# Rotation tables in two buffers, reordered queues in the S5 stage, and one block for the branch stage and the tail

## The chip, the cores and the metric

One core of one Trainium2 chip runs the whole program. The metric is the time of one execution in device microseconds (us), lower is better. The core has five instruction queues that run side by side and meet only at semaphores: PE (TensorE, matrix products), DVE (VectorE), ACT (ScalarE), POOL (GpSimd) and SP (SyncE, which here only issues transfers). Within one queue, instructions start in the order in which they are written; an instruction whose wait isn't met holds everything behind it in that queue.

## The reference, cut to what matters

One layer of a network with two parallel branches over 1024 latent tokens and 256 prompt tokens of 1024 channels. The part that the change touches is the S5 branch (64 groups of 16 channels, 64 complex states, both directions), and the matrix products behind it:

```python
_, hs = lax.associative_scan(_scan_combine, (a_seq, bu), reverse=reverse, axis=1)
y = (jnp.einsum('blgn,gpn->blgp', jnp.real(hs), c_re.astype(f32))
     - jnp.einsum('blgn,gpn->blgp', jnp.imag(hs), c_im.astype(f32)))
...
y_s = jax.nn.gelu((y_f + y_r + s5_d[l].astype(f32) * ug).reshape(bsz, n_tok, S5_W))
y_s = y_s * jax.nn.sigmoid(y_s @ w_glu[l].astype(f32) + b_glu[l].astype(f32))
y_b = y_s @ w_br_b[l].astype(f32)
merged = jax.nn.sigmoid(gate_a) * y_a + jax.nn.sigmoid(gate_b) * y_b
out = merged @ w_out[l].astype(f32)
```

Then follow the second norm, the gated MLP and the final norm.

## The kernel before, in words

The program is a row of stages: input and modulation, the DeltaNet heads, S5, branches, tail. Every large product is split into three bf16 products; a weight tile of 128 columns is loaded by SP (`load_tile`, L159 and L160), its high part copied by ACT (`split_high`, L166), its low part subtracted by POOL (`split_low`, L171), and multiplied by PE (L182). The next tile of the same slot can be loaded only after the low part of the one before.

**The S5 stage** (`phase_s5`) handles the 64 groups in 16 blocks b of four groups. The sequence of a chunked scan is turned into a real scan by rotating with tables of cosines and sines. Each engine has a list written out by hand, and each block's steps in it are these:

- POOL: `first_angles(b+1)` and six calls of `double(n)` fill the rotation tables `rot_cos`, `rot_sin` of the next block; `low_parts(g)` does the low part of a weight tile wherever a tile has ended.
- ACT: `positions(b+1)` copies the rotation tables into the tables by position (ten copies, L2363 to L2372), `decays(b+1)` scales the scan's factors (L2380), `read_y(b)` takes the block's outputs out of PSUM (L2410), `second_outputs(b+1)` (L2397, L2398) and `rows(b+1)` (L2404, the Toeplitz rows out of PSUM) prepare the next block's weights, `weights(b+1)` reads the transposed input tables (L2389 to L2391), and `store_chunks(g)` (L2346, then a DMA from ACT's queue, then `split_high`) finishes chunks of the fill.
- PE: `kernel_rows(b)` (L2283 to L2285), `turn_weights(b+1)` (eight transposes, L2259), `chunk_inputs(b, d)` for the forward and the backward direction (L2269), `outputs(b)` (L2298 to L2302). Between them stands `fill(g)` (L2249), four gaps per block of the remaining products of the gate and branch weights, 28 equal units of 256 columns each (gaps 35 to 37 are empty, and some before and behind are short).
- DVE: `input_tables`, two `scan`s (L2479 to L2497), `output_tables`.
- SP: `store_y(b)`, `toeplitz(b)` (eight transfers that wait for `rows(b)`, L2130), `next_weights(g)` (loads a weight tile once the low part of an earlier one is done), and behind `next_weights(4b+1)` the eight transfers `load_u(b+1)` (L2123) that `chunk_inputs(b+1, 0)` waits for.

`kernel_rows` and `turn_weights` use the same PSUM banks: `turn_weights(b+1)` waits until ACT's `rows(b)` has read them (`s.ks`), and `kernel_rows(b+1)` until `read_y(b)` has (`s.yread`). A weight tile ends in gap 4b+4 of blocks 0, 1 and 2, in gap 4b+1 of blocks 4 to 7, and in gap 4b+2 or 4b+3 of later ones. In the gaps 4b+4 of blocks 0 to 5 and 10 to 12 a chunk ends.

**The branch stage and the tail** (`phase_branches`, `phase_tail`) each have a block of queues of their own, with a meeting of all engines between them. The last tile of the branch products gives the eighth part of `merged`, whose low part (L2714) is the last thing of the branch block; the tail begins with four pairs of tiles of the output product on `ys`, which is read in eight parts of 128 channels.

Of the kernel before, what the change touches and what calls it, by code (L numbers as in the profile page):

```python
# [19 lines left out]
P = 128  # L20
# [27 lines left out]
L5 = 8  # L48
# [1705 lines left out]
def phase_s5(K):  # L1754
# [7 lines left out]
    with ExitStack() as st:  # L1762
# [276 lines left out]
        nat_c, nat_s = f("rot_cos", [P, 2, GB, NE]), f("rot_sin", [P, 2, GB, NE])  # L2039
# [74 lines left out]
        with nc.Block() as block:  # L2114
# [67 lines left out]
            def _(pool):  # L2182
# [23 lines left out]
                for n in (1, 2, 4, 8, 16, 32):  # L2206
                    double(n)
                pool.drain().then_inc(s.tables, 1)
                low_parts(0)
                for b in range(NB):  # L2210
                    more = b + 1 < NB
                    if more:
                        first_angles(b + 1)
                        for n in (1, 2, 4, 8):
                            double(n)
                    low_parts(4 * b + 1)
                    if more:
                        for n in (16, 32):
                            double(n)
                        pool.drain().then_inc(s.tables, 1)  # L2220
# [4 lines left out]
            def _(pe):  # L2225
# [107 lines left out]
            def _(act):  # L2333
# [24 lines left out]
                def positions(b):  # L2358
                    far, near, prompt = slice(0, MID5), slice(MID5, NC5_S + 1), slice(PROMPT5, POS5)
# [174 lines left out]
def phase_branches(K, x, ys, ys2):  # L2534
# [7 lines left out]
    with ExitStack() as st:  # L2542
        out = [K.ps(f"b_out{s}", [P, 1536], st) for s in range(2)]
# [16 lines left out]
        with K.nc.Block() as block:  # L2560
            @block.sync
            def _(sync):
                def load_slice(k):
                    if k >= 2:
                        sync.wait_ge(s_g, k - 1)
                    for dst, src in ((y, K.scratch_y), (u, K.scratch_u)):
                        sync.dma_start(dst[k % 2], src[k]).then_inc(s_in[k % 2], 16)

                def load_parts(j):
                    if j >= 2:  # L2570
                        sync.wait_ge(s_mlo, j - 1)
                    elif j:
                        sync.wait_ge(s_lo, KT)
                    else:
                        wait_tile(K, sync, qa, 1)
                    for i in range(3):
                        sync.dma_start(parts(j)[:, i, :], K.scratch_g[(0, 2 * KT, KT)[i] + j]).then_inc(s_parts[j % 2], 16)

                for k in range(3):
                    load_slice(k)  # L2580
                load_pair(K, sync, q0, "glu", 0)
                for k in range(3, KT):
                    load_slice(k)
                for slot in range(2):
                    sync.wait_ge(K.tile_read[slot], qa + 2)
                    sync.dma_start(K.scratch_g[3 * KT - 2 + slot], late[slot]).then_inc(s_late_out, 16)
                load_parts(0)
                load_pair(K, sync, q0 + 1, "glu", 1)
                sync.wait_ge(s_late_out, 32)
                sync.wait_ge(s_slo, KT)  # L2590
                sync.dma_start(x[:, :, :], K.scratch_x).then_inc(s_x, 16)
                for j in range(2, KT // 2):
                    load_pair(K, sync, q0 + j, "glu", j)
                load_pair(K, sync, q1, "branch_b", 0)
                load_parts(1)
                load_pair(K, sync, q1 + 1, "branch_b", 1)
                load_parts(2)
                load_parts(3)
                load_pair(K, sync, q1 + 2, "branch_b", 2)
                load_parts(4)  # L2600
                load_parts(5)
                load_pair(K, sync, q1 + 3, "branch_b", 3)
                load_parts(6)
                load_parts(7)
                load_pair(K, sync, q1 + 4, "out", 0)

            @block.gpsimd
            def _(pool):
                for j in range(KT // 2):
                    low_pair(K, pool, q0 + j, "glu")  # L2610
                for j in range(KT):
                    split_low(K, pool, q1 + j // 2, j % 2)
                    if j < GATE_J0:
                        pool.wait_ge(s_sa, j + 1)
                    pool.wait_ge(s_parts[j % 2], 48 * (j // 2 + 1))
                    pool.tensor_tensor(parts(j)[:, 0, :], parts(j)[:, 0, :], parts(j)[:, 1, :], ALU.mult).then_inc(s_ga, 1)
                low_pair(K, pool, q1 + 4, "out")

            @block.tensor
            def _(pe):  # L2620
                for slot in range(2):
                    multiply_tile(K, pe, qa, slot, out[slot], K.hn)
                for first, end in ((0, 3), (3, 4), (4, 5), (5, 6), (6, 7), (7, 8)):
                    pe.wait_ge(s_slo, end)
                    for slot in range(2):
                        if first == 0:
                            pe.wait_ge(K.w_low, 2 * q0 + slot + 3)
                            pe.wait_ge(K.tile_read[slot], q0 + 1)
                        multiply_part(K, pe, slot, out[slot], ys, 9 * first, 9 * (end - first))
                for j in range(1, KT // 2):  # L2630
                    for slot in range(2):
                        multiply_tile(K, pe, q0 + j, slot, out[slot], ys)
                for j in range(KT):
                    if j == 0:
                        pe.wait_ge(s_lo, KT)
                    multiply_tile(K, pe, q1 + j // 2, j % 2, out[j % 2], ys2)

            @block.scalar
            def _(act):
                for k in range(KT):  # L2640
                    act.wait_ge(s_v, k + 1)
                    if k >= 2:
                        act.wait_ge(s_slo, k - 1)
                    for t0, c0, n in PARTS5:
                        i = act.activation(g[k % 2][:, t0:t0 + n * L5].rearrange("p (c t) -> p t c", t=L5), y[k % 2][:, :, c0:c0 + n], ACT.Gelu_apprx_tanh)
                    i.then_inc(s_g, 1)
                    act.wait_ge(s_g, k + 1)
                    act.activation(ys[:, 0, k, :], g[k % 2], ACT.Copy).then_inc(s_shi, 1)
                    if k in (2, 4):
                        slot = k // 2 - 1  # L2650
                        wait_tile(K, act, qa, slot)
                        act.activation(late[slot], out[slot][:, 0:T], ACT.Copy).then_inc(K.tile_read[slot], 1)
                        split_high(K, act, q0, slot)
                for k in range(KT):
                    q, slot = q0 + k // 2, k % 2
                    if k >= 2:
                        act.wait_ge(s_y, k - 1)
                    wait_tile(K, act, q, slot)
                    act.activation(sg[slot], out[slot][:, 0:T], ACT.Sigmoid, bias=K.b_glu[:, k:k + 1]).then_inc(K.tile_read[slot], 1)
                    split_high(K, act, q + 1, slot)  # L2660
                    act.wait_ge(s_y, k + 1)
                    act.activation(ys2[:, 0, k, :], yy[slot], ACT.Copy).then_inc(s_hi, 1)
                def gates(j):
                    act.wait_ge(s_parts[j % 2], 48 * (j // 2 + 1))
                    act.activation(parts(j)[:, 0, :], parts(j)[:, 0, :], ACT.Sigmoid).then_inc(s_sa, 1)
                    act.activation(parts(j)[:, 2, :], parts(j)[:, 2, :], ACT.Sigmoid).then_inc(s_sb, 1)

                gates(0)
                for j in range(KT):
                    split_high(K, act, q1 + j // 2 + 1, j % 2)  # L2670
                    act.wait_ge(s_mg, j + 1)
# [638 lines left out]
```

## Time and profile before

| | us |
|---|---|
| median of 3 runs | 3110.75 (3104.74 to 3111.46) |
| the profiled execution's own time | 3109.15 |
| its span | 3107.4 |
| PE busy / DVE / ACT / POOL | 2758.5 / 1495.4 / 1105.8 / 1307.4 |

The S5 block loop stands from about 1383 to 1838 us of the span, the branch stage from 1846 to 2109, the tail behind it. In a row of the timeline stand start, duration, engine, line, operation, the tiles written and read, and how many instructions are merged; in square brackets the engine's idle time just before and what ended it.

### The profile page before, as it was taken

Reading aid. Unit: us, or ns where it says so; the run is one execution under the profiler, and the core shown is the slowest. Engines: PE = TensorE matmul, PEld = TensorE weight load, DVE = VectorE, ACT = ScalarE, POOL = GpSimd, SP = SyncE. Lnnn points to the kernel's source line nnn. Section 1 sums busy time; section 2 is a strip of 40 time slices with the busy share of each in tenths; the row PEclk is TensorE's granted clock in tenths of the full one; section 3 lists DMA queues with packets and bytes.
Section 4 is the critical chain, followed back from the end, with each engine's and each line's share of the span. In section 5 each row is a group of like instructions: output and inputs, shape, how many; then the busy total and the mean of one; then the engine's idle time right before and its main releaser. Section 6 shows DMA issues by size and latency. Waiting matters only on the chain. (4 is left out here: it accounts for less than half of the span.)

```text
span 3107.4 us, 54034 instructions
## 1 busy us (share of the span) xinstructions
PE 2758.5 (89%) x22266; PEld 1835.8 (59%) x22481; DVE 1495.4 (48%) x2080; ACT 1105.8 (36%) x1844; POOL 1307.4 (42%) x1413
## 2 busy tenths in 40 slices
PE   5667999989999987978889988998779999999996
PEld 2235667757667665546667754454357657756754
DVE  4235555646556544668778944341463213311322
ACT  4123343443434424325455535221443213311322
POOL 1126343433533341156887812242476226514621
PEclk8787988989999898989999989999889999999998
DMA  7422122121221220522224336251011111111111
GB/s 289 166 73 74 32 82 74 47 78 57 73 77 45 71 91 27 140 65 61 73 73 130 77 95 231 70 183 41 14 42 49 47 33 50 41 55 42 42 41 69
DMA packets 244006, 242.21 MB, mean 78 GB/s; under 512 B 26221, under 2 KB 215966, under 8 KB 240438
## 3 DMA queue, kind: packets, MB, share of 16 engines
q1 hardware_dynamic: 231526, 208.63, 22.1%
q10 hardware_dynamic: 10656, 19.70, 1.8%
q0 software_dynamic: 1584, 10.49, 0.9%
q8 instruction: 174, 2.85, 0.4%
q14 instruction: 66, 0.54, 0.1%
HBM read 191.12 MB, written 43.45 MB: 75 GB/s over the span
## 5 line engine op out<-in xcount | busy, mean ns | idle before, releaser
L1078 PE MATMUL bank<-hn,w_pair 128*128 128x512 bf16 (+1 forms) x2794 | 576.5, 358 | 33.0 <-issue 10.2
L171 POOL TENSOR_TENSOR w_pair<-w_raw,w_pair 128x1024 bf16<-128x1024 f32 (+1 forms) x112 | 251.9, 2249 | 740.5 <-ACT w_pair L166 738.9
L1078 PEld LDWEIGHTS bank<-hn,w_pair 128*128 128x128 bf16 x2880 | 289.5, 101 | 256.0 <-issue 59.1
L182 PE MATMUL t_bank<-ys,w_pair 128*128 128x512 bf16 (+1 forms) x2114 | 393.9, 345 | 10.9 <-PEq L2560 8.4
L2936 PE MATMUL t_bank<-hn,w_pair 128*128 128x320 bf16 x2112 | 301.5, 305 | 33.0 <-DVE hn L3181 31.8
L182 PEld LDWEIGHTS t_bank<-ys,w_pair 128*128 128x128 bf16 x2160 | 212.6, 98 | 187.5 <-issue 13.4
L2936 PEld LDWEIGHTS t_bank<-hn,w_pair 128*128 128x128 bf16 x2112 | 209.3, 100 | 121.9 <-DVE hn L3181 25.1
L166 ACT ACTIVATE w_pair<-w_raw 128x1024 bf16<-128x1024 f32 (+1 forms) x112 | 116.6, 1041 | 380.3 <-PE t_bank L182 254.7
L182 PE MATMUL b_out<-ys,w_pair 128*128 128x512 bf16 (+1 forms) x1129 | 211.3, 347 | 16.4 <-POOL w_pair L171 8.7
L2249 PE MATMUL s_banks<-hn,w_pair 128*128 128x512 bf16 (+1 forms) x971 | 188.2, 347 | 7.0 <-PEq L1810 4.9
L182 PEld LDWEIGHTS b_out<-ys,w_pair 128*128 128x128 bf16 x1152 | 113.6, 99 | 114.1 <-POOL w_pair L171 9.5
L2723 DVE SCALAR_TENSOR_TENSOR merged<-t_bank,mod,merged 128x1024 f32<-128x1024 f32 (+3 forms) x48 | 40.2, 879 | 272.1 <-PE t_bank L182 272.1
L2249 PEld LDWEIGHTS s_banks<-hn,w_pair 128*128 128x128 bf16 x1008 | 98.4, 99 | 86.6 <-issue 7.5
L2936 PE MATMUL t_bank<-ys,t_op 128*128 128x320 bf16 x1056 | 147.0, 299 | 0.5 <-issue 0.5
L2936 PEld LDWEIGHTS t_bank<-ys,t_op 128*128 128x128 bf16 x1056 | 103.3, 98 | 40.8 <-issue 0.8
L182 PE MATMUL s_bank<-hn,w_pair 128*128 128x512 bf16 (+1 forms) x563 | 109.2, 348 | 9.5 <-PEq L152 8.9
L1401 ACT ACTIVATE u<-bank 128x128 f32<-128x128 f32 x80 | 22.0, 276 | 246.4 <-PE bank L1156 246.2
L993 POOL TENSOR_TENSOR at<-at,cum 128x1280 f32<-128x1280 f32 x16 | 37.2, 2325 | 162.6 <-DMA at<-scratch_cum 162.6
L2269 PE MATMUL s_banks<-u_block,w 128*128 128x161 f32 x512 | 84.5, 322 | 21.6 <-issue 17.0
L3212 DVE TENSOR_TENSOR t_norm<-t_norm,t_bank 128x640 f32<-128x640 f32 x22 | 18.1, 821 | 176.8 <-PE t_bank L2936 176.8
L1620 DVE SCALAR_TENSOR_TENSOR state<-state,carry,bank 128x128 f32<-128x128 f32 x128 | 38.6, 345 | 129.8 <-PE bank L1165 129.5
L1322 ACT ACTIVATE raw<-bank 128x512 f32<-128x512 f32 (+1 forms) x72 | 37.6, 524 | 166.1 <-PE bank L1078 166.1
(457 smaller groups left out, 5378.1 us busy)
## 6 DMA issues: line engine op xcount, KB each, us to landing
w_raw<-in_w_in SPq DMA_DIRECT2D x56, 512.0 KB, 3.9
w_ada_rows<-in_w_ada SPq DMA_DIRECT2D x24, 1024.0 KB, 5.2
w_raw<-in_w_gu SPq DMA_DIRECT2D x44, 512.0 KB, 4.5
hn<-scratch_g SPq DMA_DIRECT2D x24, 640.0 KB, 5.9
mat<-scratch_cum SPq DMA_DIRECT2D x16, 640.0 KB, 4.9
at<-scratch_cum SPq DMA_DIRECT2D x16, 640.0 KB, 5.6
qg<-scratch_cum SPq DMA_DIRECT2D x16, 640.0 KB, 8.2
w_raw<-in_w_down SPq DMA_DIRECT2D x16, 512.0 KB, 3.9
```

The costliest lines, as they stand in the source:

```text
L166: act.activation(K.w_pair[:, slot, 0, 0:kt, :], K.w_raw[:, slot, 0:kt, :], ACT.Copy).then_inc(K.w_high, 1)
L171: pool.tensor_tensor(K.w_pair[:, slot, 1, 0:kt, :], K.w_raw[:, slot, 0:kt, :], K.w_pair[:, slot, 0, 0:kt, :], ALU.subtract).then_inc(K.w_l ...
L182: mm = pe.matmul(out[:, c0:c0 + cn], K.w_pair[:, slot, w, k, :], x[:, a, k, c0:c0 + cn], start=i < 3, stop=i >= 9 * kt - 3)
L993: pool.tensor_tensor(at[:, d], at[:, d], per_tok(K.cum[:, d, n, :], NB), ALU.subtract)
L1078: mm = pe.matmul(bank[:, 6 + n % 2, 0:cn], K.w_pair[:, slot, w, k, :], K.hn[:, a, k, c0:c0 + cn], start=i == 0, stop=i == 23)
L1322: act.activation(out, bank[:, 6 + i % 2, 0:cn], func).then_inc(s.chunk_read, 1)
L1401: act.activation(u[:, c, :], bank[:, c, C:2 * C], ACT.Copy, scale=bp[:, h % 2, 1, t:t + 1] if d else 1.0).then_inc(s.u, 1)
L1620: dve.scalar_tensor_tensor(out=sv, in0=sv, scalar=K.carry[:, d, h, t:t + 1], in1=b, op0=ALU.mult, op1=ALU.add).then_inc(s.state, 1)
L2249: mm = pe.matmul(out, K.w_pair[:, slot, wv, k, :], K.hn[:, a, k, c0:c0 + cn], start=i == 0, stop=i == 3 * KT - 1)
L2269: mm = pe.matmul(out[:, g, 0:NC5], lhs[:, b % 2, d, g, :], u[:, b % 2, g, :], start=True, stop=True)
L2723: i = dve.scalar_tensor_tensor(out=v, in0=out[:, a:a + n], scalar=K.mod[:, bass.ds(j + gate * KT, 1), c:c + 1].rearrange("p o c -> p (o c) ...
L2936: mm = pe.matmul(o[:, h, :], op(i, w)[:, k * P:(k + 1) * P], comb(i, a, k)[:, h * N320:(h + 1) * N320], start=begin and k == 0 and n == 0, ...
```

## The change

In the S5 stage the rotation tables get a second buffer, so that `first_angles(b)` waits for `positions(b-2)` rather than `positions(b-1)`. On PE `turn_weights(b+1)` and `chunk_inputs(b, 1)` are moved ahead of `fill(4b+1)`, and on ACT `weights(b+1)` ahead of `store_chunks(4b+1)`. On ACT `read_y(b)` is moved ahead of `decays(b+1)`. The branch stage and the tail share one block and one PSUM tensor; the output product's first pair of tiles is written out in front of the loop: seven of eight parts of both tiles once seven parts of `merged` are there, and then the eighth of both. Lines that only change their indentation are left out here.

```diff
-        nat_c, nat_s = f("rot_cos", [P, 2, GB, NE]), f("rot_sin", [P, 2, GB, NE])
+        nat_c2, nat_s2 = f("rot_cos", [P, 2, 2, GB, NE]), f("rot_sin", [P, 2, 2, GB, NE])
...
                 def first_angles(b):
-                    if b:
-                        pool.wait_ge(s.pos, b)
+                    nat_c, nat_s = nat_c2[:, b % 2], nat_s2[:, b % 2]
+                    if b >= 2:
+                        pool.wait_ge(s.pos, b - 1)
...
-                def double(n):
-                    tc, ts = nat_c, nat_s
+                def double(b, n):
+                    tc, ts = nat_c2[:, b % 2], nat_s2[:, b % 2]
...
                 for b in range(NB):
-                    fill(4 * b + 1)
                     if b < NB - 1:
                         turn_weights(b + 1)
                     chunk_inputs(b, 1)
+                    fill(4 * b + 1)
                     fill(4 * b + 2)
...
                 for b in range(NB):
-                    store_chunks(4 * b + 1)
                     if b < NB - 1:
                         weights(b + 1)
+                    store_chunks(4 * b + 1)
                     store_chunks(4 * b + 2)
                     store_chunks(4 * b + 3)
                     if b < NB - 1:
                         positions(b + 1)
+                    read_y(b)
+                    if b < NB - 1:
                         decays(b + 1)
-                    read_y(b)
                     store_chunks(4 * b + 4)
...
-def phase_branches(K, x, ys, ys2):
+def phase_branches(K, block, bank, x, ys, ys2):
...
-        out = [K.ps(f"b_out{s}", [P, 1536], st) for s in range(2)]
+        out = [bank[:, 3 * s:3 * s + 3, :].rearrange("p b c -> p (b c)") for s in range(2)]
...
-                with pe.Fori(0, KT // 2) as j:
+            for slot in range(2):
+                pe.wait_ge(K.w_low, 2 * q0 + slot + 3)
+                pe.wait_ge(K.tile_read[slot], q0 + 1)
+                pe.wait_ge(K.merged_low, KT - 1)
+                multiply_part(K, pe, slot, out[slot], ys, 0, 9 * (KT - 1))
+            pe.wait_ge(K.merged_low, KT)
+            for slot in range(2):
+                multiply_part(K, pe, slot, out[slot], ys, 9 * (KT - 1), 9)
+            with pe.Fori(1, KT // 2) as j:
...
-            phase_branches(K, mg, ys, ys2)
-            phase_tail(K, mg, ys, ys2)
+            bank = K.ps("t_bank", [P, 8, 512], st)
+            with nc.Block() as block:
+                phase_branches(K, block, bank, mg, ys, ys2)
+                phase_tail(K, block, bank, mg, ys, ys2)
```

## Rows read from the trace of the kernel before

**Rows 1.** Windows, blocks 0 to 14 of the S5 loop: sum and mean of a block.

```profile
sum 424.00, PE 376.58 PEld 287.65 DVE 344.80 ACT 212.85 POOL 332.99; mean PE 25.11 PEld 19.18 DVE 22.99 ACT 14.19 POOL 22.20
```

**Rows 2.** Waits, 1400 to 1806 us: total us, times, longest.

```profile
POOL rot_cos L2190 <- ACT pos_sin L2372: 30.3, 11, 4.8
POOL w_pair L171 <- ACT w_pair L166: 26.7, 5, 8.4
PE s_banks L2283 <- ACT y_block L2410: 21.8, 8, 6.7
```

**Rows 3.** Timeline of PE, block 11.

```profile
1703.65 1.04 PE L2259 MATMUL s_banks<-ident,wt 128*128 128x128 f32 x8
...
1706.73 6.24 PE L2249 MATMUL s_banks<-hn,w_pair 128*128 128x256 bf16 x39
1712.80 2.36 PE L2269 MATMUL s_banks<-u_block,w 128*128 128x161 f32 x16
...
1720.82 2.97 PE L2249 MATMUL s_banks<-hn,w_pair 128*128 128x512 bf16 x13
...
1725.67 3.19 PE L2249 MATMUL s_banks<-hn,w_pair 128*128 128x512 bf16 x13
```

**Rows 4.** Timeline of ACT, end of block 11.

```profile
1718.01 2.66 ACT L2380 ACTIVATE scan_decay<-scan_keep,r 128x162 f32<-128x162 f32 x8
1720.81 0.71 ACT L2410 ACTIVATE y_block<-s_banks 128x644 f32<-128x644 f32 x1
...
1723.53 1.16 ACT L2397 ACTIVATE cq<-cc 64x1152 f32<-64x1152 f32 x1 [0.40 <-ACT gate_ring L2346]
1725.89 0.96 ACT L2404 ACTIVATE k_rows<-s_banks 16x960 f32<-16x960 f32 x1
```

**Rows 5.** Timeline of SP's queue, then of PE, blocks 11, 5 and 7.

```profile
1701.71 5.08 SPq L2130 DMA_DIRECT2D m_block<-k_rows  x8
...
1542.86 3.91 SPq L2123 DMA_DIRECT2D u_block<-scratch_u  x8
...
1548.86 2.44 PE L2269 MATMUL s_banks<-u_block,w 128*128 128x161 f32 x16 [1.74 <-issue]
1605.27 3.63 PE L2269 MATMUL s_banks<-u_block,w 128*128 128x161 f32 x16 [2.72 <-issue]
```

**Rows 6.** Timeline of ACT, then POOL, block 5: a weight tile split.

```profile
1536.31 0.38 ACT L2346 ACTIVATE gate_ring<-s_banks 128x256 f32<-128x256 f32 x1 [0.34 <-PE s_banks L2249]
1537.17 1.06 ACT L166 ACTIVATE w_pair<-w_raw 128x1024 bf16<-128x1024 f32 x1 [0.47 <-ACT gate_ring L2346]
...
1540.19 2.13 POOL L171 TENSOR_TENSOR w_pair<-w_raw,w_pair 128x1024 bf16<-128x1024 f32 x1
```

**Rows 7.** Timeline of ACT: `rows(b)` for b = 4, 8, 15.

```profile
1509.08 0.96 ACT L2404 ACTIVATE k_rows<-s_banks 16x960 f32<-16x960 f32 x1 [0.54 <-PE s_banks L2285]
...
1619.84 0.96 ACT L2404 ACTIVATE k_rows<-s_banks 16x960 f32<-16x960 f32 x1 [1.44 <-PE s_banks L2285]
...
1805.89 0.96 ACT L2404 ACTIVATE k_rows<-s_banks 16x960 f32<-16x960 f32 x1 [0.34 <-PE s_banks L2285]
```

**Rows 8.** Timelines (PE, POOL, DVE, ACT) and a window from branch stage to tail.

```profile
2084.75 16.39 PE L182 MATMUL b_out<-ys,w_pair 128*128 128x512 bf16 x88
2109.58 106.62 PE L182 MATMUL t_bank<-ys,w_pair 128*128 128x512 bf16 x564 [8.44 <-PEq L2560]
...
2102.36 2.12 POOL L171 TENSOR_TENSOR w_pair<-w_raw,w_pair 128x1024 bf16<-128x1024 f32 x1 [6.38 <-ACT w_pair L166]
...
2107.16 1.49 DVE L2714 TENSOR_TENSOR ys<-hn,ys 128x1280 bf16<-128x1280 f32 x1 [1.33 <-ACT ys L2672]
...
2125.43 1.06 ACT L166 ACTIVATE w_pair<-w_raw 128x1024 bf16<-128x1024 f32 x1 [18.30 <-PE t_bank L182]
2138.41 1.06 ACT L166 ACTIVATE w_pair<-w_raw 128x1024 bf16<-128x1024 f32 x1 [9.81 <-PE t_bank L182]
...
2110.00:2114.00 4.00, 4.00 (x13) 1.79 (x12) 0.00 (x0) 0.00 (x0) 0.00 (x0) 0.50 0.85 233
```

More of the change, by code:

```diff
@@ L2206, in _ @@
                 for n in (1, 2, 4, 8, 16, 32):
-                    double(n)
+                    double(0, n)
                 pool.drain().then_inc(s.tables, 1)
@@ L2214, in _ @@
                         for n in (1, 2, 4, 8):
-                            double(n)
+                            double(b + 1, n)
                     low_parts(4 * b + 1)
@@ L2218, in _ @@
                         for n in (16, 32):
-                            double(n)
+                            double(b + 1, n)
                         pool.drain().then_inc(s.tables, 1)
@@ new lines, in _ @@
+        @block.gpsimd
+        def _(pool):
+            for j in range(KT // 2):
+                low_pair(K, pool, q0 + j, "glu")
+            for j in range(KT):
+                split_low(K, pool, q1 + j // 2, j % 2)
+                if j < GATE_J0:
+                    pool.wait_ge(s_sa, j + 1)
+                pool.wait_ge(s_parts[j % 2], 48 * (j // 2 + 1))
+                pool.tensor_tensor(parts(j)[:, 0, :], parts(j)[:, 0, :], parts(j)[:, 1, :], ALU.mult).then_inc(s_ga, 1)
+            low_pair(K, pool, q1 + 4, "out")
@@ new lines, in _ @@
+        @block.tensor
+        def _(pe):
+            for slot in range(2):
+                multiply_tile(K, pe, qa, slot, out[slot], K.hn)
+            for first, end in ((0, 3), (3, 4), (4, 5), (5, 6), (6, 7), (7, 8)):
+                pe.wait_ge(s_slo, end)
+                for slot in range(2):
+                    if first == 0:
+                        pe.wait_ge(K.w_low, 2 * q0 + slot + 3)
+                        pe.wait_ge(K.tile_read[slot], q0 + 1)
+                    multiply_part(K, pe, slot, out[slot], ys, 9 * first, 9 * (end - first))
+            for j in range(1, KT // 2):
+                for slot in range(2):
+                    multiply_tile(K, pe, q0 + j, slot, out[slot], ys)
+            for j in range(KT):
+                if j == 0:
+                    pe.wait_ge(s_lo, KT)
+                multiply_tile(K, pe, q1 + j // 2, j % 2, out[j % 2], ys2)
@@ L2737, in half_view, with phase_tail @@
     return a.rearrange("p (h c) -> p h c", h=2)
-def phase_tail(K, x, ys, ys2):
+def phase_tail(K, block_, bank, x, ys, ys2):
     nc = K.nc
@@ new lines, in _, with load_gate_up @@
+        @block_.sync
+        def _(sync):
+            def load_gate_up(m):
+                if not starts_part(m):
+                    sync.wait_ge(g_lo, 7 * (m - 1) + 6)
+                for slot in range(2):
+                    if starts_part(m):
+                        q = down_q[part_of[m]] - 1 if m == 0 else down_q[part_of[m] - 1] + KT // 2 - 1
+                        sync.wait_ge(K.w_low, 2 * q + slot + 3)
+                    src = wgu[:, m * P + slot * D_FF:m * P + slot * D_FF + P]
+                    sync.dma_start(K.w_raw[:, slot, :, :], src.rearrange("(k p) c -> p k c", p=P)).then_inc(g_in, 16)
+            with sync.Fori(1, KT // 2) as j:
+                load_pair(K, sync, q0 + j, "out", j)
+            load_gate_up(0)
+            for p, (f0, n) in enumerate(parts):
+                for m in range(f0 + 1, f0 + n):
+                    load_gate_up(m)
+                sync.wait_ge(g_lo, 7 * (f0 + n))
+                for j in range(KT // 2):
+                    load_pair(K, sync, down_q[p] + j, f"down_{p}", j)
+                if p + 1 < len(parts):
+                    load_gate_up(f0 + n)
+            for t in range(NT):
+                sync.wait_ge(f_row_dve if t % 2 else f_row_act, t // 2 + 1)
+                dst = K.o["y_sample"][0, t * P:(t + 1) * P] if t < NS // P else K.o["y_prompt"][0, t * P - NS:(t + 1) * P - NS]
+                sync.dma_start(dst, rows[:, t, :]).then_inc(f_out, 16)
+            sync.wait_ge(f_out, 16 * NT)
```

1014 lines of the change are left out of this document (481 added, 533 removed).

## The prediction, made before the changed kernel ran

> **What bounds the kernel now.** I read the page's 40 slices first (PE is the busiest engine nearly everywhere), then windows block by block, then the waits, and then the timelines of single queues. In the S5 loop PE works 25.1 us of the 28.3 that a block takes on average, DVE 23.0, POOL 22.2 and ACT 14.2 [rows 1]: PE leads, but three engines are so close that the lists' order decides. Three waits stand out: POOL waits for the position copies (30.3 us), POOL for the high part of a weight tile (26.7), PE for ACT's `read_y` (21.8) [rows 2]. The reader is to see that these are links of one ring. I take as its mark R(b), the end of ACT's `rows(b)`: 1510.04 for block 4, 1620.80 for block 8, 1806.85 for block 15 [rows 7]. So blocks 4 to 7 take 110.8 us, 27.7 each, and blocks 8 to 14 take 186.1, 26.6 each. Outside S5, PE idles 8.44 us between the branch stage and the tail [rows 8]. These are the places that the change touches.
>
> **The change, part by part.**
>
> *PE's new order.* `turn_weights(b+1)` writes the banks that `rows(b)` reads, so it cannot start before R(b). Before, `fill(4b+1)` stood between `kernel_rows(b)` and the transposes and covered that. Now PE stands at R(b) with nothing in front of it, and the fill is still to be done. From R: a wake-up of 0.2 (ACT starts `rows` 0.22 after PE's last row product [rows 3, 4]), transposes and backward inputs 3.08 (1703.65 to 1706.73), three gaps of fill at 3.03 (two take 6.07, to 1712.80), next forward inputs and outputs 8.02 (to 1720.82) [rows 3]. That is 20.4 us from R(b) to O(b), the end of `outputs(b)`.
>
> *ACT's new order.* From O the chain on ACT to the next R is now a wake-up of 0.2, `read_y` 0.7, `decays` 2.6, `second_outputs` 2.4 (1723.53 to 1725.89) and `rows` 1.0, and 0.9 more where a chunk ends in gap 4b+4 (1536.31 to 1537.17) [rows 4, 6]. That is 6.9 or 7.8. PE's fill and `kernel_rows` need only 4.85 from O (1720.82 to 1725.67) [rows 3]. So `decays`, which stood ahead of `read_y` where ACT was waiting for the outputs anyway, now stands between the outputs and the rows copy; the 2.6 us that it gives back to `read_y` are no gain, since PE then waits at the transposes. Behind the waiting transposes in PE's queue are both kinds of inputs and all the fill; DVE's backward scan, SP's transfers of `toeplitz` and then of `load_u` wait for the same R.
>
> The ring is thus 27.3 us, or 28.2 with a chunk. For blocks 10 to 14 (three with, two without) 139.2. In blocks 8 and 9 the fill is short and the u load bounds: eight Toeplitz transfers 5.08, then 6.0 from the first `load_u` to the inputs (1542.86 to 1548.86) [rows 5], so 11.2 + 8.0 + 6.9 = 26.1, and up to 29 with PE slowed by the wait; I take 27 each. Sum 193 against 186.1: **+7**.
>
> *Blocks 4 to 7.* Here a weight tile ends in gap 4b+1, and SP may not issue `load_u(b+1)` before it has loaded the next weights, for which it waits on POOL's low part. With the fill moved behind the inputs, the tile ends later: R + 0.2 + 3.08 + f, where f is the rest of the tile in that gap, 4, 12, 20 and 28 of 28 units, so 0.4, 1.3, 2.2 and 3.0. Then ACT 0.34 + 0.86 + 1.06, POOL 0.1 + 2.13 [rows 6], SP 0.54 (1542.32 to 1542.86), and 6.0 to the inputs [rows 5]: R + 14.3 + f, where PE is ready at R + 12.4. It waits 2.4 to 5 us. O comes 8.0 later, R' 6.9 later still: 29.2 + f, and 0.9 more for the chunks of blocks 4 and 5. The four sum to 125.5 against 110.8: **+15**. POOL's second buffer helps nothing here: it stands at the low part early and waits for PE.
>
> *The second buffer* removes POOL's wait for the positions. In blocks 0 to 2 the tile ends in gap 4b+4 and POOL waits for ACT's `split_high` behind `positions`, `read_y` and `decays`, in whichever order; the ring tables, positions, split is the same sum as before, and POOL's 8.4 us stay [rows 2]. Only the first tables start sooner, while the first fill (3.0) moves behind the first transposes: **+1** for blocks 0 to 3, between −2 and +4. In later blocks POOL (22.2 of work) runs ahead of a ring of 27, and its saved wait lies beside PE's.
>
> *The clock.* After 1.74 idle the inputs took 2.44 us, after 2.72 idle 3.63 [rows 5]; after 8.44 idle the granted clock was 0.50, the 1.2 GHz level [rows 8]. PE's waits of 2 to 5 us sit on that edge: nothing if it holds, 12 us if ten blocks lose 1.2. I take **+4**.
>
> *One block.* PE is done with the branch products at 2101.14 and starts the tail at 2109.58, when the last part of `merged` is ready (2107.16 + 1.49) and the engines have met [rows 8]. Now it starts at once on seven parts of the first tile, which last 11.4 us (seven eighths of 12.98); the second tile's weights (2102.36 + 2.12) and the eighth part have come by then. The first tile's split came at 2125.43 and the second's at 2138.41, so a tile takes 12.98 and the first one 15.7, at the lower clock [rows 8]. The new pair runs from 2101.15 to 2127.1. A new stall follows: the first tile ends only one eighth (1.6) ahead of the pair's end, at 2125.5, and its slot's next weights need 0.15 + 1.06 + 2.13 and two wake-ups of 0.1 [rows 6, 8]: PE goes on at 2129.0 instead of 2138.3. **−9.3**; without the stall −11.2, with the clock lost in it −6.5.
>
> **The sum.** +1 +15 +7 +4 = +27 in S5, −9.3 behind it: +17.7 on the profiled 3109.15, or 3127. The median of the runs shown is 1.6 above that execution, so I say 3128.
>
> **The rivals.** (a) The waits only change places: PE's wait for `read_y` (21.8) goes, one of the same size comes at the transposes, S5 stays within 3 us, and the tail's 9.3 are kept: 3101, between 3097 and 3105. For it speaks that `read_y` comes 2.6 sooner; against it that the rows copy, not `read_y`, releases what follows.
>
> (b) The other side: the ring is POOL's. The wait of 30.3 us [rows 2] is all that holds the tables back, the second buffer lets them run ahead, and blocks fall to PE's work of 25.1: 2.6 times four and 1.5 times seven, 21 us, with the tail 3080. It decides if R comes within 0.2 us of PE's last row product and `load_u` is issued before R + 6.4 (12.4 less 6.0). Against it: ACT's 6.9 behind O, which POOL is no part of. [...]
>
> (c) Worse: POOL's tables, no longer held back, fall on DVE's scans, and DVE (23.0 per block) becomes the bound. Above 27.3, each microsecond more costs some 12: 3140 at one, 3152 at two. The Trainium skill (GPSIMD Engine Reference, section Specifications) says that POOL shares its SBUF interfaces with DVE and contends with DVE instructions that read two SBUF inputs, as the scans do; it speaks against a POOL that runs freely. Both engines do the same work as before, so I give it little.
>
> **Chances.** My forecast 0.70 (3117 to 3146: the low end without the clock's loss, with −2 in the first blocks, 26.1 in blocks 8 and 9, and −11.2 in the tail; the high end with 12 for the clock, +4, 29 and −6.5), (a) 0.15, (b) 0.08, (c) 0.07. A measurement of this kernel tells about 0.2%, 6.2 us, from no change (its three runs spread over 6.7). Faster: (b) and nearly all of (a), 0.21. Same: the rest of (a) and the lowest edge of my own case, 0.08. Slower: 0.71. The range takes in my case and (a): 3098 to 3146.
>
> **What would show it.** In the profile after: PE's wait ahead of `turn_weights` on `k_rows` (L2404), near nothing before, of 2 to 3 us in nearly every block; waits of PE at `chunk_inputs` for `u_block` of 2 to 5 us in blocks 4 to 7; the waits for `read_y` gone; POOL's wait for the positions gone; R to R of 27 to 28 late and 30 to 32 in blocks 4 to 7; the tail's first pair without a gap and a stall of about 2 us behind it. I am wrong if R follows PE's row products at once (ACT was free earlier than I think), if SP issues `load_u` of blocks 5 to 8 as soon after R as before, or if the wait for R is paid back by less DVE waiting.

## The result, and the profile after

The changed kernel takes 3129.25 us (median of 11 runs, 3124.96 to 3138.90), the kernel before 3111.46 in the same comparison. The ratio is 1.0055, with a 95% interval of 1.0038 to 1.0072, so the change costs 12 to 22 us. The forecast was 3128.

I compare the two traces by ACT's `rows(b)` [rows 7], from here on by its start, which is 0.96 us ahead of its end each time, so that the lengths are those between the prediction's marks R(b). In the windows below the columns are the stretch, its length, and busy time and count on PE, PEld, DVE, ACT and POOL, then the granted clock, the DMA share and GB/s. First the kernel before, from R(0) to R(4), to R(8) and to R(15):

```profile
1382.37:1509.08 126.71, 104.41 (x665) 78.77 (x674) 97.91 (x113) 57.25 (x127) 90.99 (x173) 0.92 0.24 58
1509.08:1619.84 110.76, 102.28 (x668) 76.77 (x679) 87.80 (x107) 56.94 (x127) 89.61 (x165) 0.98 0.31 76
1619.84:1805.89 186.05, 168.79 (x1121) 131.61 (x1137) 158.79 (x185) 98.33 (x219) 153.01 (x268) 0.96 0.36 97
```

The same three stretches of the changed kernel:

```profile
1367.33:1488.89 121.56, 106.19 (x678) 82.31 (x686) 97.42 (x113) 57.39 (x127) 82.98 (x163) 0.94 0.25 62
1488.89:1628.67 139.78, 113.65 (x669) 87.89 (x678) 97.77 (x109) 57.42 (x127) 92.81 (x175) 0.89 0.24 60
1628.67:1823.98 195.31, 173.34 (x1123) 137.44 (x1142) 148.08 (x185) 97.99 (x219) 138.56 (x255) 0.94 0.35 93
```

Blocks 0 to 3 became 5.1 us shorter, blocks 4 to 7 29.0 longer, blocks 8 to 14 9.3 longer: +33.1 in the loop. PE's busy time grew from 375.5 to 393.2 us over the three stretches (+17.7), and its idle time by the other 15.4. Of the 17.7, 3.0 are work that moved in: the first gap of fill ran ahead of R(0) before, while PE waited for the rows copy, and lies behind it now (PE's timeline, two rows of before and then one of the changed kernel):

```profile
1372.24 2.97 PE L2249 MATMUL s_banks<-hn,w_pair 128*128 128x512 bf16 x13
1383.48 1.94 PE L2259 MATMUL s_banks<-ident,wt 128*128 128x128 f32 x8 [8.26 <-ACT k_rows L2404]
```

```profile
1368.44 1.94 PE L2260 MATMUL s_banks<-ident,wt 128*128 128x128 f32 x8 [12.28 <-ACT k_rows L2406]
```

The other 14.7 are the same instructions running slower, and the granted clock is lower there, 0.89 against 0.98 in the middle stretch. DVE's busy time did not grow (344.5 and 343.3). The waits in S5 from block 1 to the end (engine and line, who was waited for, total us, times, longest), beside [rows 2]:

```profile
POOL w_pair L171 <- ACT w_pair L166: 91.9, 12, 12.6
ACT y_block L2412 <- PE s_banks L2303: 42.2, 10, 7.6
PE s_banks L2260 <- ACT k_rows L2406: 37.0, 13, 4.6
PE s_banks L2270 <- issue: 19.0, 5, 5.3
```

POOL's wait for the positions is gone, PE's for `read_y` (L2284) is down to 0.9 us in all. PE now waits 2.8 us on average at `turn_weights` (L2260) for the rows copy, and ACT waits for PE ahead of `read_y`.

Outside the loop, the first pair of tail tiles follows the branch products without a gap, and one stall of 1.88 us stands behind it (PE's timeline: start, duration, in brackets the idle time before and its releaser):

```profile
2153.41 78.05 PE L182 MATMUL t_bank<-ys,w_pair 128*128 128x512 bf16 x423 [1.88 <-POOL w_pair L171]
...
2231.30 2.31 PE L2983 MATMUL t_bank<-t_total,ones 128*128 128x512 f32 x6
```

From the start of DVE's last read of a branch product (2125.68; before, 2101.24) to the first `t_total` sum (2231.30; before, 2216.03) it is 105.6 us in place of 114.8: -9.2.

The rest of the profile's difference lies outside these two stretches: the part ahead of S5 is 15.05 us shorter (POOL's first table starts at 1340.27, before at 1355.32), the stretch from R(15) to the first branch product 3.0 longer, the branch products 3.3 longer, and the two sums at the very end took 4.26 and 4.41 us, before 2.29 and 3.20. With +33.1 and -9.2 that is the +18.6 between the two spans (3107.4 and 3126.0).

### The profile page after: what moved, and what is told of

It reads as the page before. It is cut to its first block and busy times, and to the rows that moved or that the text cites. A ratio compares the mean times of both kernels' runs of the same rounds, so it can differ in the third digit from the quotient of the medians.

```text
span 3126.0 us, 54020 instructions
## 1 busy us (share of the span) xinstructions
PE 2763.5 (88%) x22267; PEld 1850.8 (59%) x22481; DVE 1492.6 (48%) x2080; ACT 1105.6 (35%) x1844; POOL 1292.5 (41%) x1413
## 5 line engine op out<-in xcount | busy, mean ns | idle before, releaser
L182 PE MATMUL t_bank<-ys,w_pair 128*128 128x512 bf16 (+1 forms) x3243 | 606.0, 346 | 20.5 <-POOL w_pair L171 10.7
L1078 PE MATMUL bank<-hn,w_pair 128*128 128x512 bf16 (+1 forms) x2794 | 569.7, 355 | 33.7 <-issue 10.9
L182 PEld LDWEIGHTS t_bank<-ys,w_pair 128*128 128x128 bf16 x3312 | 326.3, 99 | 295.5 <-issue 12.2
L2938 PEld LDWEIGHTS t_bank<-hn,w_pair 128*128 128x128 bf16 x2112 | 209.2, 99 | 121.0 <-DVE hn L3191 24.5
L2270 PE MATMUL s_banks<-u_block,w 128*128 128x161 f32 x512 | 99.8, 361 | 19.0 <-issue 19.0
L2270 PEld LDWEIGHTS s_banks<-u_block,w 128*128 128x128 f32 x512 | 95.4, 242 | 23.0 <-issue 22.0
L182 PEld LDWEIGHTS s_bank<-hn,w_pair 128*128 128x128 bf16 x576 | 56.9, 99 | 54.4 <-issue 10.6
```

Of the source, the lines that this page charges most:

```text
L182: mm = pe.matmul(out[:, c0:c0 + cn], K.w_pair[:, slot, w, k, :], x[:, a, k, c0:c0 + cn], start=i < 3, stop=i >= 9 * kt - 3)
L1078: mm = pe.matmul(bank[:, 6 + n % 2, 0:cn], K.w_pair[:, slot, w, k, :], K.hn[:, a, k, c0:c0 + cn], start=i == 0, stop=i == 23)
L2270: mm = pe.matmul(out[:, g, 0:NC5], lhs[:, b % 2, d, g, :], u[:, b % 2, g, :], start=True, stop=True)
L2938: mm = pe.matmul(o[:, h, :], op(i, w)[:, k * P:(k + 1) * P], comb(i, a, k)[:, h * N320:(h + 1) * N320], start=begin and k == 0 and n == 0, ...
```

## The experiments

The table has, for each run, the median, the ratio to the kernel before timed beside it with its 95% interval, and from its profile the three stretches of S5, R(0) to R(4), R(4) to R(8) and R(8) to R(15), in us. The kernel before had medians of 3111.5 to 3115.6 beside the different runs, so that runs are better compared by their ratios.

| kernel | median us | ratio | blocks 0-3 | 4-7 | 8-14 |
|---|---|---|---|---|---|
| before | 3111.5 | | 126.7 | 110.8 | 186.1 |
| changed | 3129.3 | 1.0055 (1.0038 to 1.0072) | 121.6 | 139.8 | 195.3 |
| 1 tail only | 3097.7 | 0.9946 (0.9926 to 0.9966) | 126.9 | 109.5 | 184.3 |
| 2 S5 only | 3141.0 | 1.0075 (1.0046 to 1.0104) | 121.5 | 139.7 | 192.3 |
| 3 fill back in front | 3099.9 | 0.9948 (0.9927 to 0.9969) | 125.6 | 111.8 | 187.2 |
| 4 decays back in front | 3122.1 | 1.0029 (1.0010 to 1.0049) | 124.0 | 132.5 | 186.1 |
| 5 u load first | 3128.2 | 1.0050 (1.0031 to 1.0068) | 121.4 | 134.3 | 190.9 |
| 6 second buffer only | 3103.5 | 0.9964 (0.9946 to 0.9981) | 121.0 | 108.6 | 183.7 |
| 7 decays back, u load first | 3125.0 | 1.0028 (1.0013 to 1.0043) | 123.8 | 137.3 | 185.1 |
| 8 tables a block ahead | 3106.6 | 0.9981 (0.9964 to 0.9998) | 122.0 | 111.4 | 194.1 |
| 9 doublings first | 3133.7 | 1.0052 (1.0033 to 1.0071) | 122.0 | 143.8 | 192.4 |
| 10 doublings and u load first | 3100.7 | 0.9947 (0.9928 to 0.9966) | 122.0 | 110.6 | 189.1 |
| 11 early tables | 3076.0 | 0.9861 (0.9836 to 0.9885) | 108.7 | 107.9 | 183.6 |
| 12 early tables, u load first | 3078.1 | 0.9878 (0.9859 to 0.9897) | 111.8 | 104.9 | 181.2 |

The stretches of S5 repeat well between kernels with the same S5 code (before and run 1; changed and run 2: within 3 us each), better than the whole time does. Each is read from one profile.

**Runs 1 and 2: the two halves of the change.** Run 1 is the kernel before with the one block, run 2 the changed kernel with two blocks.

```diff
+            bank = K.ps("t_bank", [P, 8, 512], st)
+            with nc.Block() as block:
+                phase_branches(K, block, bank, mg, ys, ys2)
+                phase_tail(K, block, bank, mg, ys, ys2)
```

> S5 as before, branch stage and tail in one block. My theory: the one block is worth its -9.3 us by itself, whatever S5 does: about 3102 us where the kernel before takes 3111, TensorE goes through the first pair without a gap and then stands about 2 us for the next weights. Rival: the gain is eaten by the lower granted clock that TensorE gets when it no longer rests there, or by that stall: 3108 us or more.

> S5 as in the changed kernel, branch stage and tail in two blocks as before. My theory: the S5 loop alone costs what the whole change costs plus what the tail gives back, 18 + 9 = +27 us: about 3138 us. Rival: the tail gives nothing and S5 alone costs the 18: 3129 us.

Run 1 is 16.8 us faster than before (10.6 to 23.0), more than the 9 expected; run 2 is 23.4 slower (14 to 32), where 27 was expected. From the first branch product to the first `t_total` sum, the three profiles with two blocks took 369.7, 372.2 and 372.9 us, the eleven with one block 360.1 to 364.3: -9.1 on the means. That is the forecast's term. The rival of run 1, 3108 or more, is out, and so is its lower clock: from DVE's last read of a branch product to the first `t_total` sum the granted clock is 1.00 in run 1 and 0.96 before (windows of the kernel before, then of run 1):

```profile
2101.24:2216.03 114.79, 105.82 (x564) 57.15 (x577) 17.78 (x17) 17.56 (x15) 32.06 (x13) 0.96 0.13 37
```

```profile
2096.62:2202.24 105.62, 103.74 (x577) 56.14 (x576) 17.72 (x17) 17.35 (x15) 32.05 (x13) 1.00 0.12 35
```

Of run 1's further 7 us, its profile has 2.9 in S5 and 4.4 ahead of S5, and it changed neither. By the ratios the S5 half costs 23 us (run 2 against the kernel before) or 34 (changed kernel against run 1), and the tail half gives 17 (run 1 against the kernel before) or 6 (changed kernel against run 2). The whole time thus tells the halves only to some 8 us; the mean of each pair, 29 and 12, is near the 27 and 9 that were expected.

**Run 3: the fill back in front.**

```diff
-                    if b < NB - 1:
-                        turn_weights(b + 1)
-                    chunk_inputs(b, 1)
                     fill(4 * b + 1)
+                    if b < NB - 1:
+                        turn_weights(b + 1)
+                    chunk_inputs(b, 1)
...
-                    if b < NB - 1:
-                        weights(b + 1)
                     store_chunks(4 * b + 1)
+                    if b < NB - 1:
+                        weights(b + 1)
```

> The changed kernel with only this undone: TensorE does fill(4b+1) ahead of turn_weights and chunk_inputs again, and ACT its store_chunks ahead of weights. The second table buffer, decays behind read_y and the one block stay. My theory: the fill again covers the time from the outputs to the rows copy, TensorE's wait at turn_weights (37 us over 13 blocks) and those at chunk_inputs go, and S5 comes to the time of before or some 8 us below it, since read_y no longer stands behind decays: 3094 us (3085 to 3103). Rival, contention: the freely running POOL slows DVE and the order is innocent: 3120 or more. Rival, decays: the 2.6 us of decays in front of second_outputs and rows are the loss by themselves: 3110 to 3120.

This one edit takes 29 us off the changed kernel (3129.3 to 3099.9; by the ratios 33), and blocks 4 to 7 fall from 139.8 to 111.8. The loss comes from the moved fill; contention and the decays alone are out. But S5 came back only to the level of before (424.6 us against 423.5), not 8 below it. Run 6 says why.

**Run 4: decays back in front of `read_y`.**

```diff
-                    read_y(b)
                     if b < NB - 1:
                         decays(b + 1)
+                    read_y(b)
```

> The changed kernel with only this undone: decays(b+1) stands ahead of read_y(b) again. My theory: from the outputs to the rows copy it is then TensorE's fill and kernel_rows (4.85 us) and the copy (about 1.2), 6.05 us, instead of ACT's 6.9 or 7.8; that is 0.85 to 1.75 us less in each of 15 blocks, 13 to 26, about -18: 3111 us (3104 to 3117). Rival, the lost cover alone: the rows copy releases TensorE as late as before and the time stays within 5 us of the changed kernel: 3124 to 3134.

The median fell by 7, not 18. Blocks 8 to 14 went back to the 186.1 of before, as ACT's chain would have it: there the loss is the decays between the outputs and the rows copy. Blocks 4 to 7 kept 132.5. Something else held them.

**Run 5: the u load first.**

```diff
-                    next_weights(4 * b + 1)
                     if 1 <= b < NB - 1:
                         load_u(b + 1)
+                    next_weights(4 * b + 1)
```

> The changed kernel with SP's order altered in one place: load_u(b+1) is issued ahead of next_weights(4b+1), so that it no longer stands behind a wait for POOL's low part. My theory: TensorE's waits at chunk_inputs in the blocks in which a tile ends in gap 4b+1 (R + 14.3 + f against R + 12.4, so 2.3, 3.2, 4.1 and 4.9 us, 14.5 in all) go, and blocks 4 to 7 take some 15 us less, a few more if the granted clock rises with it: about 3113 us where the changed kernel takes 3129. Rival: the inputs wait for the rows copy and the Toeplitz transfers anyway and the u load is hidden behind them: 3126 or more.

A miss: 3128. In blocks 4 to 7 PE's waits at `chunk_inputs` (15.6 us in four blocks) went, but waits of 10.7 at `kernel_rows` for `read_y` came, those at `turn_weights` grew from 11.2 to 13.6, and 134.3 of 139.8 us remained. Block 6 of the changed kernel shows two paths of nearly the same length (timelines of PE, POOL, SP and ACT from the end of its rows copy, 1559.23, on):

```profile
1559.37 1.80 PE L2260 MATMUL s_banks<-ident,wt 128*128 128x128 f32 x8 [2.73 <-ACT k_rows L2406]
1560.97 3.33 PE L2270 MATMUL s_banks<-u_block,w 128*128 128x161 f32 x16
...
1564.14 9.25 PE L2250 MATMUL s_banks<-hn,w_pair 128*128 128x256 bf16 x51
1577.42 4.63 PE L2270 MATMUL s_banks<-u_block,w 128*128 128x161 f32 x16 [4.03 <-issue]
...
1568.50 2.17 POOL L171 TENSOR_TENSOR w_pair<-w_raw,w_pair 128x1024 bf16<-128x1024 f32 x1 [11.84 <-ACT w_pair L166]
1570.63 0.99 POOL L2200 TENSOR_TENSOR rot_tmp<-rot_cos 128x128 f32<-128x128 f32 x1
...
1581.56 1.17 POOL L2203 TENSOR_TENSOR rot_sin<-rot_tmp 128x256 f32<-128x256 f32 x1
...
1570.77 0.40 SPq L160 DMA_DIRECT2D w_raw<-in_w_br_a  x1
1571.22 3.92 SPq L2123 DMA_DIRECT2D u_block<-scratch_u  x8
...
1567.36 1.06 ACT L166 ACTIVATE w_pair<-w_raw 128x1024 bf16<-128x1024 f32 x1 [0.46 <-ACT gate_ring L2347]
...
1582.88 0.63 ACT L2365 ACTIVATE pos_cos<-rot_cos 128x512 f32<-128x512 f32 x1 [10.58 <-POOLq L2221]
...
1588.30 0.71 ACT L2412 ACTIVATE y_block<-s_banks 128x644 f32<-128x644 f32 x1 [2.21 <-PE s_banks L2303]
1588.90 2.66 ACT L2382 ACTIVATE scan_decay<-scan_keep,r 128x162 f32<-128x162 f32 x8
...
1593.94 0.96 ACT L2406 ACTIVATE k_rows<-s_banks 16x960 f32<-16x960 f32 x1
```

The moved fill ends the tile, ACT splits its high part (1567.36), POOL its low part (to 1570.67). From there one path is the forecast's: SP loads the next weights, then u, and PE's inputs start at 1577.42 after 4.03 us of waiting. The other starts behind the same low part on POOL: the doublings of 16 and 32, 12.1 us (1570.63 to 1582.73), then ACT's positions (from 1582.88 to 1586.09), then `read_y`, which could have started only 2.2 us sooner than it did. Whoever mends one path meets the other.

**Run 6: the second buffer alone**, on the kernel before.

```diff
-        nat_c, nat_s = f("rot_cos", [P, 2, GB, NE]), f("rot_sin", [P, 2, GB, NE])
+        nat_c2, nat_s2 = f("rot_cos", [P, 2, 2, GB, NE]), f("rot_sin", [P, 2, 2, GB, NE])
...
-                    if b:
-                        pool.wait_ge(s.pos, b)
+                    if b >= 2:
+                        pool.wait_ge(s.pos, b - 1)
```

> The kernel before with the second table buffer and nothing else of the change. My theory: POOL's wait for the positions (30 us over 11 blocks) lies beside other waits, and in blocks 0 to 2 POOL stands at the low part of a weight tile in any case, so S5 stays within 4 us: 3108 to 3114 where the kernel before takes 3112. Rival, POOL's ring: the wait is all that holds the tables back, and S5 loses some 21 us: about 3090.

It is 11 us faster (6 to 17), between the two theories: S5 takes 413.3 us in place of 423.5, and 5.8 of the 10 are in blocks 0 to 3. That is about half of the 21 us of rival (b). Run 3 is this S5 with the decays behind `read_y`, and takes 424.6: by these two profiles that move costs 11 us by itself, even under the fill.

**Run 7: decays back and the u load first**, the edits of runs 4 and 5 together on the changed kernel.

> The changed kernel with decays(b+1) ahead of read_y(b) again and load_u(b+1) ahead of next_weights(4b+1); TensorE keeps the new order, with the fill behind the backward inputs. My theory: the moved fill costs only through these two paths, ACT's chain from the outputs to the rows copy and SP's late u load; with both mended S5 is back within 5 us of the kernel before and the tail's gain is left: about 3103 us (3098 to 3110). Rival: TensorE's wait at R costs by itself whatever ACT and SP do, as nothing stands in front of it: 3115 or more.

A second miss: blocks 4 to 7 took 137.3. The path over POOL's doublings was untouched, and the decays (2.65 us a block) now stood in it, between positions and `read_y`: PE waited 20.9 us for `read_y` there (waits from R(4) to R(8)). Runs 9 and 10 therefore go by what stands behind the low part on POOL.

```profile
PE s_banks L2284 <- ACT y_block L2412: 20.9, 4, 6.5
```

**Run 8: the tables a whole block ahead**, on the kernel of run 3.

```diff
+                tables(0)
+                low_parts(0)
+                tables(1)
                 for b in range(NB):
                     low_parts(4 * b + 1)
+                    if b < NB - 2:
+                        tables(b + 2)
...
```

> The changed kernel with fill(4b+1) back in front (as in the run with the fill back), and POOL's tables two blocks ahead: all of tables(b+2) behind low_parts(4b+1), which the second buffer allows. My theory: in blocks 0 to 3 the ring is POOL's low part 2.1, the tables 23 to 24, ACT's positions 3.1, read_y 0.7, decays 2.6 and the split 1.5, some 33 us; with the tables a block earlier they leave that ring, and blocks 0 to 3 fall from 31 to some 27 us each, later ones by little: about 3082 us (3072 to 3090) where the run with the fill back took 3100. Rival, contention: DVE's scans, which took 3.33 us beside POOL and 1.51 alone, or TensorE's wait for the rows copy, set the same pace: 3095 or more.

A miss: 3106.6, in the rival's range, though not by its contention. The blocks from R(0), R(2) and R(3) took 27.2, 27.1 and 26.7 us as expected, but that from R(1) 41.1 and that from R(9) 34.1. In the first, POOL, still busy with tables, came to a tile's low part late; SP loaded the next weights only after it, then eight Toeplitz transfers, then u, and PE stood 12.67 us at `chunk_inputs` (timelines of POOL, SP and PE):

```profile
1405.71 3.03 POOL L171 TENSOR_TENSOR w_pair<-w_raw,w_pair 128x1024 bf16<-128x1024 f32 x1 [0.24 <-issue]
...
1408.87 0.39 SPq L160 DMA_DIRECT2D w_raw<-in_w_in  x1
1409.37 5.08 SPq L2130 DMA_DIRECT2D m_block<-k_rows  x8
1414.49 4.12 SPq L2123 DMA_DIRECT2D u_block<-scratch_u  x8
...
1420.16 4.63 PE L2267 MATMUL s_banks<-u_block,w 128*128 128x161 f32 x16 [12.67 <-issue]
```

**Runs 9 and 10: all doublings ahead of the low part**, on the changed kernel; run 10 with the u load first as well.

```diff
-                        for n in (1, 2, 4, 8):
+                        for n in (1, 2, 4, 8, 16, 32):
                             double(b + 1, n)
+                        pool.drain().then_inc(s.tables, 1)
                     low_parts(4 * b + 1)
-                    if more:
-                        for n in (16, 32):
-                            double(b + 1, n)
-                        pool.drain().then_inc(s.tables, 1)
```

> The changed kernel with one edit on POOL: all six doublings of tables(b+1) stand ahead of low_parts(4b+1), not only the first four. My theory now: blocks 4 to 7 have two rings of nearly one length. One goes over SP's late u load. The other goes over POOL: the moved fill ends the tile later, POOL's low part waits for it, the doublings of 16 and 32 (12 us) wait behind the low part, and the positions, read_y and the rows copy behind them. With the second alone mended the u load still holds: blocks 4 to 7 stay at 135 to 143 us, where the changed kernel has 139.8 and the run with the u load first 134.3, and the time at 3124 to 3132. Rival, only POOL's ring counts: blocks 4 to 7 fall to some 115 us, the time to 3105.

> As the run with the doublings first, and load_u(b+1) ahead of next_weights(4b+1) as well, so that both rings are mended; TensorE and ACT keep the order of the changed kernel. My theory: where one mend alone gave nothing, the two together bring blocks 4 to 7 down to ACT's chain of 27.3 to 28.2 us, 110 to 115 us in all, with the granted clock back at 0.95 or more, and the time to about 3103 us (3097 to 3110). Rival: TensorE's wait at R, with no fill in front of it, holds by itself: blocks 4 to 7 at 125 or more, the time at 3115 or more.

Windows from R(4) to R(8): of run 5 (u load first), run 9 (doublings first) and run 10 (both).

```profile
1498.02:1632.31 134.29, 109.69 (x669) 83.30 (x678) 98.47 (x108) 57.05 (x127) 94.05 (x172) 0.91 0.25 62
```

```profile
1508.31:1652.09 143.78, 113.86 (x678) 87.70 (x678) 87.67 (x109) 57.50 (x127) 96.56 (x183) 0.88 0.23 58
```

```profile
1492.27:1602.89 110.62, 101.62 (x678) 76.78 (x678) 89.14 (x108) 57.52 (x127) 97.63 (x172) 0.98 0.31 75
```

Each mend alone leaves these blocks at 134 or 144 us, both together bring them to 110.6, with the clock at 0.98 and PE's idle time at 9.0. PE still waits 10.1 us at `turn_weights` in these four blocks, and yet they take no longer than before (110.8), so that wait alone costs almost nothing. Run 9's time came 1.7 us above its expected band and its blocks 4 to 7 0.8 above theirs, with the ratio of the changed kernel; run 10's lie in their own. Run 9 also paid for its mend in block 4: ACT had split the tile by 1515.05, POOL came to the low part from the doublings only at 1520.13, and the u load stood behind that (timelines of POOL and PE):

```profile
1520.13 2.44 POOL L171 TENSOR_TENSOR w_pair<-w_raw,w_pair 128x1024 bf16<-128x1024 f32 x1 [0.24 <-issue]
...
1529.03 4.63 PE L2267 MATMUL s_banks<-u_block,w 128*128 128x161 f32 x16 [7.28 <-issue]
```

**Runs 11 and 12: a version that beats both kernels.** The S5 order of before, the second buffer, the one block, and POOL's first four doublings of the next tables ahead of the low part of gap 4b+4 (`early_angles` is `first_angles` with the doublings of 1 to 8, `late_angles` those of 16 and 32); run 12 with the u load first as well.

```diff
                 for b in range(NB):
                     low_parts(4 * b + 1)
                     if b < NB - 1:
                         late_angles(b + 1)
                     low_parts(4 * b + 2)
                     low_parts(4 * b + 3)
+                    if b < NB - 2:
+                        early_angles(b + 2)
                     low_parts(4 * b + 4)
```

> The S5 order of the kernel before with the second table buffer, the one block for branch stage and tail, and POOL's first four doublings of tables(b+2) ahead of low_parts(4b+4). My theory: in blocks 0 to 2, where a tile ends in gap 4b+4, the ring is POOL's low part, the whole tables, positions and the split, some 31 to 35 us; with the first part of the tables done while POOL waited for the split anyway (8 to 10 us), these blocks fall to some 27 us and blocks 0 to 3 from 121 us to about 108. With the 10 of the second buffer and the tail: about 3080 us (3072 to 3092). Rival: the split only comes earlier into a wait for TensorE or DVE, and the time stays at the sum of the two single runs, 3090 to 3098.

> As the run with the early tables, and load_u(b+1) ahead of next_weights(4b+1). My theory: TensorE's waits at chunk_inputs (13 us over 9 blocks and 5 for one transfer with the second buffer alone) shrink by 3 to 8 us: 3 to 8 us less than the run with the early tables. Rival: the u load was hidden in this order: within 3 us of it.

Run 11 takes 3076.0 us, 1.4% below the kernel before (1.1 to 1.6%) and inside its band. Where run 6 has POOL idle 9.68 us ahead of the low part in block 0 and starting the next tables behind it, run 11 comes straight from the tables to the low part (POOL's timelines, run 6 and then run 11):

```profile
1393.44 2.14 POOL L171 TENSOR_TENSOR w_pair<-w_raw,w_pair 128x1024 bf16<-128x1024 f32 x1 [9.68 <-ACT w_pair L166]
1395.52 0.10 POOL L2191 MEMSET rot_cos<- 128x8 f32 x1
```

```profile
1407.33 2.53 POOL L171 TENSOR_TENSOR w_pair<-w_raw,w_pair 128x1024 bf16<-128x1024 f32 x1
```

Blocks 0 to 3 fall to 108.7 us (windows of run 11):

```profile
1379.75:1488.43 108.68, 100.89 (x673) 77.56 (x674) 90.18 (x112) 58.21 (x127) 95.71 (x169) 0.96 0.28 69
1488.43:1596.34 107.91, 102.48 (x680) 76.44 (x680) 86.73 (x108) 57.08 (x128) 92.74 (x158) 0.98 0.30 75
1596.34:1779.90 183.56, 168.49 (x1137) 130.68 (x1136) 157.44 (x185) 98.80 (x219) 158.78 (x265) 0.96 0.37 100
```

PE's work is 371.9 of 400.2 us there. The u load first adds nothing that can be measured in this order (3078.1; S5 takes 397.9 us), as the rival of run 12 had it.

## Why the prediction was right

The total came out within 1.3 us, and its sign and its mechanism were right. That it came so close is luck: inside S5, PE's idle time and the fill that moved in made up 18.4 us where the terms other than the clock's summed to 23, PE's slower work made up 14.7 where 4 was taken, and by the marks S5 and the tail together lost 24 us (21 with run 2's S5) where 17.7 was forecast and the medians differ by 17.8.

- **The order at R.** Right. PE waits at `turn_weights` in 13 blocks, 37.0 us, where 2 to 3 us in nearly each block were named; the `read_y` wait went. Run 3 shows that the moved fill makes the loss.
- **ACT's chain, blocks 8 to 14.** +9.3 (in run 2, +6.2) where +7 was summed. Run 4 shows that it is the decays: with them back in front these blocks take 186.1, the time of before.
- **Blocks 4 to 7.** +29.0 where +15 was summed. The late u load was there as described: waits of 2.20 to 5.31 us where 2.4 to 5 were named. Block 6 took 35.7 in place of 31.4: inputs start at R + 18.2 (summed: 16.5), and from there to the end of the outputs it is 10.8 us (summed: 8.0); the last part, 6.6, is 0.3 shorter than summed. Both surplus terms are PE's own slower work. After a wait of 2.73 us at `turn_weights`, transposes and backward inputs took 1.80 and 3.33 us; after the wait of 4.03 the forward inputs took 4.63 us at a granted clock of 0.50, the 1.2 GHz level, and 2.36 in run 10, where they did not wait (a window of the changed kernel, and PE's timeline of run 10).

```profile
1577.42:1582.05 4.63, 4.63 (x17) 4.63 (x18) 4.33 (x5) 0.00 (x0) 4.49 (x5) 0.50 0.00 0
```

```profile
1562.56 2.36 PE L2267 MATMUL s_banks<-u_block,w 128*128 128x161 f32 x16
```

- **The clock.** The term that failed in size: +4 was taken for all of S5, with 12 as the upper end. PE's busy time grew by 17.7 us over the loop (15.7 in run 2); without the 3.0 of fill that moved in, 14.7 (12.7) are slower work, 11.4 of it in blocks 4 to 7. The price of a wait was taken from waits of 1.74 and 2.72 us [rows 5], of which the longer cost 1.2 us; that of 4.03 cost 2.3.
- **The step that failed in substance.** "POOL's second buffer helps nothing here: it stands at the low part early and waits for PE." It does stand there (91.9 us in the waits above), but what stands behind it on POOL was not followed: the doublings, then positions and `read_y`, a second path only 2.2 us shorter. It did not change the sum, as the u load came last; it changes what mends the loss, as runs 5, 7, 9 and 10 show.
- **The second buffer.** +1 was given to blocks 0 to 3; they took 5.1 less, though 3.0 of fill moved in, and run 6 shows 5.8 less from the buffer alone. The ring was summed for blocks 0 to 2; 4.2 of the 5.1 stand between R(3) and R(4), where no tile ends and the tables can run ahead. That POOL keeps waiting for the split there was right, and run 11 shows what that wait was worth.
- **One block.** -9.3 summed, -9.2 between the marks, with a stall of 1.88 us where 2 was named.
- **The rivals.** (a) fell with the loop's +33.1. (b) is half true for the buffer alone and was outweighed by the moves. (c) fell: DVE's busy time is that of before. The Trainium skill (GPSIMD Engine Reference, section Specifications) has POOL contending with DVE instructions that read two SBUF inputs. The trace agrees in single instructions (in the changed kernel, DVE's product `pq` at 1568.83 took 2.53 us beside POOL's low part; the same product at 1556.62 took 0.83), not in the total.

In S5 the loss is thus +33 in the changed kernel's profile and +30 in run 2's, where +27 was summed; with the tail's -9 that is 24 or 21, just above and at the upper end of the measured 12 to 22. The 15 us by which the profile is shorter ahead of S5 lie in code that the change does not touch; the last section says what varies there.

## What to carry to other kernels

Before you move filler work behind a wait, list what the end of that filler releases on every queue, and go on past the first instruction that it releases: here a weight tile's end released SP's load of u and POOL's last doublings, and either path alone held the block. When one mend gives nothing and the wait shows up at another line, try the second mend together with the first before you drop either. A second buffer pays in full only if the owner's queue is ordered so that it can use the time in which it stood waiting: 10 us in S5 without that here, 23 with it.

## What the runs showed of the hardware

A TensorE wait was paid twice: after 4.03 us of idle time the next 16 products ran at the 1.2 GHz level and took 4.63 us in place of 2.36. After the waits of 2.20, 4.05 and 5.31 us in the blocks beside it the same products took 2.44, 4.10 and 4.63. So waits which added 17.6 us to PE's idle time in blocks 4 to 7 added 11.4 to its work as well.

Unchanged parts vary by as much as the change is worth. POOL's first table, up to which the code is the same in all fourteen profiles, started between 1340.27 and 1359.30; from there to R(0) all took 27.02 to 27.08. Most of that spread goes with the granted clock: it was 0.91 up to the first table in the six profiles that reached it before 1350, and 0.90 in the three that reached it after 1355. In runs 10 and 9, the earliest and the latest whose count of PE's instructions is the same and highest (windows), PE's busy time differs by 14.9 us of the 16.0:

```profile
0.00:1343.28 1343.28, 1174.40 (x12516) 793.35 (x12516) 707.73 (x1247) 511.07 (x883) 450.38 (x434) 0.91 0.27 88
0.00:1359.30 1359.30, 1189.26 (x12516) 798.96 (x12516) 709.08 (x1247) 511.28 (x883) 450.08 (x434) 0.90 0.27 87
```

So a single profile tells of 10 us only by marks inside the changed stretch, and the whole time only over several runs.
